# Eleven projections of a three-branch layer as full-precision matmuls, and a 160-column unit in 320-column products

**Profile.** How to read it: one execution, slowest core, us unless ns; L and a number is a source line. 1 busy time by engine, 2 the same in 40 slices (tenths; PEclk the granted TensorE clock), 3 DMA queues, 4 the chain that set the end, 5 groups by cost and what they waited for, 6 DMA issues and landing times.

```text
span 574.5 us, 8677 instructions; the slowest of 8 cores (562.8 to 574.5 us)
## 1 busy us (share of the span) xinstructions
PE 517.3 (90%) x3349; PEld 443.4 (77%) x3349; DVE 407.8 (71%) x755; ACT 292.4 (51%) x415; POOL 87.7 (15%) x103
## 2 busy tenths in 40 slices
...
GB/s 254 84 296 75 74 74 74 45 105 190 117 188 2 74 73 73 76 74 12 123 134 155 147 110 2 132 168 323 219 281 167 286 236 320 134 109 243 191 183 38
DMA packets 46921, 81.29 MB, mean 141 GB/s; under 512 B 26912, under 2 KB 27936, under 8 KB 46496
## 3 DMA queue, kind: packets, MB, share of 16 engines
...
HBM read 77.57 MB, written 3.15 MB: 140 GB/s over the span
## 4 chain that ended last, share of the span: by engine, by line
PE 42%; DVE 23%; issue 18%; ACT 9%; DMA 6%; POOL 2%; SPq 0%; DVEq 0%
PE acc L721 11%; PE acc L723 10%; PE acc L722 10%; DVE w_lo_sb L1305 4%; DMA w_raw_sb<-units 3%; DVE steps_sb L1399 3%; DVE steps_sb L1397 3%; DMA x_raw_sb<-x_t 2%; ACT w_hi_sb L1132 2%; DVE x_lo_sb L1305 2%; ACT area_sb L1224 2%; PE bank_t L744 2%; DVE mg_sb L1327 2%; PE bank_a L1008 1%; POOL rot_tmp_sb L664 1%
## 5 line engine op out<-in xcount | busy, mean ns | idle before, releaser
L1305 DVE TENSOR_TENSOR w_lo_sb<-w_raw_sb,w_hi_sb 128x1024 fp32r<-128x1024 f32 x90 | 113.8, 1279 | 48.9 <-ACT w_hi_sb L1132 48.1
L721 PE MATMUL acc<-w_hi_sb,x_hi_sb 128*128 128x256 f32 (+2 forms) x378 | 118.8, 314 | 17.1 <-DVE x_lo_sb L1296 12.2
L1132 ACT ACTIVATE w_hi_sb<-w_raw_sb 128x1024 fp32r<-128x1024 f32 x90 | 94.0, 1056 | 68.8 <-DMA w_raw_sb<-units 58.0
L722 PE MATMUL acc<-w_lo_sb,x_hi_sb 128*128 128x256 f32 (+2 forms) x378 | 115.0, 304 | 0.0
L723 PE MATMUL acc<-w_hi_sb,x_lo_sb 128*128 128x256 f32 (+2 forms) x378 | 114.8, 304 | 0.0
L721 PEld LDWEIGHTS acc<-w_hi_sb,x_hi_sb 128*128 128x128 f32 x378 | 74.4, 197 | 24.0 <-issue 14.1
L721 PE MATMUL acc<-x_hi_sb,w_hi_sb 128*128 128x512 f32 (+2 forms) x224 | 89.1, 398 | 0.0
L723 PE MATMUL acc<-x_hi_sb,w_lo_sb 128*128 128x512 f32 (+2 forms) x224 | 84.0, 375 | 0.0
L722 PE MATMUL acc<-x_lo_sb,w_hi_sb 128*128 128x512 f32 (+2 forms) x224 | 83.7, 374 | 0.0
L722 PEld LDWEIGHTS acc<-w_lo_sb,x_hi_sb 128*128 128x128 f32 x378 | 74.5, 197 | 2.6 <-issue 0.5
L723 PEld LDWEIGHTS acc<-w_hi_sb,x_lo_sb 128*128 128x128 f32 x378 | 74.4, 197 | 2.6
...
## 6 DMA issues: line engine op xcount, KB each, us to landing
...
```

The source lines that it names most:

```text
L721: mm(dst, left_hi, right_hi, start=first, stop=False, skip_group_check=True)
L722: mm(dst, left_hi, right_lo, start=False, stop=False, skip_group_check=True)
L1132: act.activation(w_h, w_r, ACT.Copy).then_inc(w_hi_done, 1)
L1305: dve.tensor_tensor(w_l, w_r, w_h.bitcast(F32), ALU.subtract).then_inc(w_split, 1)
```

**Timings so far.**

| | before |
|---|---|
| median of 3 runs | 574.82 us |
| profiled execution: time; span of its slowest core | 576.33 us; 574.5 us |
| spans of the 8 cores | 562.8 to 574.5 us |
| PE, DVE, ACT, POOL busy | 517.3, 407.8, 292.4, 87.7 us |
| splits of weights in the span: DVE `w_lo`/`x_lo` L1305; ACT L1132 | 90 + 32 of 1279 and 1236 ns; 1056 and 1053 ns |
| first matmul, released by VectorE's split of the first x tile | 10.99 us |
| DMA of the first x tile, on the chain of waits | 1.19 us, 7.31 long |

**Task.**

```python
def _layer(x, p_i, w_in, ...):                     # x is 1 x 1024 x 1024, float32
    h = x @ w_in
    (ra_q, ra_k, ra_v, ra_z, gd_qkv, gd_beta, gd_a, gd_z,
     ns_q, ns_kc, ns_vc, ns_ks, ns_vs, ns_kw, ns_vw, ns_gate, ns_z, merge) = _split(h, IN_SPLITS)
    ret = _retention(ra_q..., ra_k..., ra_v...)
    o_a = _group_norm(ret).reshape(B, S, RET_V).astype(x.dtype) * jax.nn.silu(ra_z)
    qkv = jax.nn.silu(_causal_conv(gd_qkv, conv_w))
    gdn = _gated_delta_net(gq..., gk..., gv..., beta, g)
    o_b = _rms_norm(gdn, gdn_norm_w).reshape(B, S, GDN_V).astype(x.dtype) * jax.nn.silu(gd_z)
    o_c = _nsa(ns_q, ns_kc, ns_vc, ns_ks, ns_vs, ns_kw, ns_vw, ns_gate, ...) * jax.nn.silu(ns_z)
    g_a, g_b, g_c = jnp.split(jax.nn.sigmoid(merge), 3, axis=-1)
    mixed = g_a * (o_a @ w_br_a) + g_b * (o_b @ w_br_b) + g_c * (o_c @ w_br_c)
    sub = mixed @ w_out
    ple = jax.nn.sigmoid(x @ w_ple_gate) * (p_i @ w_ple)
    return _layer_norm(ALPHA * x + sub + ple, ln_g, ln_b)
```

**Modification.**

1. `WHOLE`: eleven own groups (rz, gz, nz, m0 to m5, pg0, pg1; 44 of the 74 pieces) are multiplied as they were loaded, in full fp32, by an unsplit copy of the core's own x tile (`x_whole`, one more load of 512 KB). These pieces have no split on ScalarE and VectorE and hold their ring slot until TensorE has used them.
2. The unit `vs` (160 columns used) multiplies x_hi by [w_hi, w_lo] in one 320-column product and x_lo by w_hi in one of 160 columns; VectorE adds the two halves of the bank (`vsum`, in place of ScalarE's copy).
3. The own groups' order is free: pg0, ple0, pg1, ple1 now stand between the second branch's products and the third's. Event lists of all engines are new.
4. The x tiles of the first half are loaded and split in two pieces each, and seven matmuls on zeros (`warm`) are run first.

```diff
+WARM_UP = 7
-HALF_UNITS = ("rv0 gk0 gk1 vs gv0 gv1 rk0 cc kk rk1 rv1".split(),
+HALF_UNITS = ("rv0 gk0 gk1 vs gv0 kk gv1 rk0 cc rk1 rv1".split(),
-OWN_JOBS = "rq nq rz gz nz pg0 pg1 m0 m1 m3 m2 m4 m5".split()
+JOBS = "nq rq gz rz nz m3 m2 m0 m1 m4 m5 br00 br01 br10 br11 pg0 ple0 pg1 ple1 br20 br21 out0 out1".split()
+WHOLE = {n: "0123" for n in ("rz", "gz", "nz", "m0", "m1", "m2", "m3", "m4", "m5", "pg0", "pg1")}
...
+                if kind == "warm":
+
+                    pe.wait_ge(zeroed, 1)
+                    for n in range(WARM_UP):
+                        mm(bank_t[:], g_state[:, 0], flat(g_state), start=True, stop=True)
...
-                    if not shared(g):
+                    if not shared(g) and whole(u):
+
+                        pe.wait_ge(x_whole_loaded, 16)
+                        pe.wait_ge(own_loaded[slot_of(u)], 16 * (u // RING + 1))
+                        raw = ring_slot(w_raw, x_raw, u).rearrange("p (k n) -> p k n", n=HS)
+                    elif not shared(g):
...
+                    if name == "vs":
+
+                        both = w_both[:, :, 2 * (u % 2):2 * (u % 2) + 2].rearrange("p c s (k n) -> p c (s k) n", n=UC)
+                        for k in range(4 * j, 4 * j + 4):
+                            mm(bank[:, 0:2 * NVS].rearrange("p (c n) -> p c n", c=2), x_hi[:, what, k], both[:, :, k, 0:NVS],
+                               start=k == 0, stop=False, skip_group_check=True)
+                            last = mm(bank[:, 0:NVS], x_lo[:, what, k], hi[:, k, 0:NVS], start=False, stop=k == KD - 1, skip_group_check=True)
+                    elif shared(g) and by_rows:
...
+                    elif whole(u):
+                        for k in range(2):
+                            last = mm(bank, x_whole[:, 2 * j + k], raw[:, k], start=j == 0 and k == 0, stop=j == len(us) - 1 and k == 1,
+                                      skip_group_check=True)
...
-                    dve.wait_ge(x_hi_done, HT * half + t + 1)
-                    dve.tensor_tensor(x_lo[:, t], x_raw[:, t], x_hi[:, t].bitcast(F32), ALU.subtract).then_inc(x_split[half], 1)
+                    half, t, piece = ev[1:]
+                    dve.wait_ge(x_hi_done, 2 * HT + t + 1 if half else 2 * t + piece + 1)
+                    ks = x_part(half, piece)
+                    dve.tensor_tensor(x_lo[:, t, ks], x_raw[:, t, ks], x_hi[:, t, ks].bitcast(F32), ALU.subtract).then_inc(x_split[half], 1)
```

More of the change, by code:

```diff
@@ L88, in unit_groups, with to_vector @@
             u = len(units) - 1
[L89 to L108, removed]
+            whats = 1 if name == "vw" or (name == "kk" and half == 0) else HT if name == "vs" else 2
+            groups += [(name, half, b, (u,) * (2 if name == "vs" else 4)) for b in range(whats)]
+    for name in JOBS:
+        if name[:2] == "br":
+            own("br", (int(name[2]), int(name[3])), name, 2)
+        elif name[:3] in ("ple", "out"):
+            own(name[:3], int(name[3]), name, 1 if name[0] == "p" else 4)
+        else:
+            own(name, 0, name, 4)
+    return units, halves, groups
+UNITS, HALVES, GROUPS = unit_groups()
 NU = len(UNITS)
 OWN_FIRST = ((0, 1), (2, 3), (4, 5, 6))
+def to_vector(g):
+    return GROUPS[g][0] in ("br", "ple", "out")
+FREED = [sum(to_vector(e) == to_vector(g) for e in range(g + 1)) for g in range(len(GROUPS))]
 def shared(g):
@@ L127, with whole, x_part @@
             OWN_PART[_u] = (_g, _used, _ends)
+def whole(j):
+    name, part = HALVES[j].split(".")
+    return part in WHOLE.get(name, "")
+def x_part(half, piece):
+    return slice(0, KD) if half else slice(KD // 2 * piece, KD // 2 * piece + KD // 2)
 def slot_of(j):
@@ L135 @@
 PE_ORDER = """
[L136 to L147, removed]
+    warm p16 turn.0.0 p4 turn.0.1 p5 turn.0.2 p4 turn.0.3 p9 knT.0.0 p1 knT.0.1 p1 knT.0.2 p1 knT.0.3 p1 Dc.0 E.0 p1 G.0 p2
@@ new lines @@
+    turn.0.4 p3 E.1 turn.0.5 p1 G.1 p3 E.2 p1 turn.0.6 G.2 p1 E.3 turn.0.7 G.3 p19 RS.0.0 p13 RS.0.1 p5 Z.0.0 Z.1.0 U.0.0 U.1.0
+    W.0.0 Z.2.0 W.1.0 Z.3.0 U.2.0 W.2.0 Z.0.1 U.3.0 U.0.1 W.3.0 Z.1.1 V.0 U.1.1 Z.2.1 S.0 U.2.1 Z.3.1 p1 KS.1 U.3.1 p1 V.1 p1
+    S.1 p2 KS.2 p4 V.2 p1 S.2 p2 KS.3 p2 V.3 p1 S.3 turn.1.0 p1 turn.1.1 p3 turn.1.2 p3 turn.1.3 p9 knT.1.0 p1 knT.1.1 p1
+    knT.1.2 p1 knT.1.3 p1 turn.1.4 p3 Dc.1 E.4 p1 G.4 p4 E.5 turn.1.5 G.5 p2 E.6 p1 turn.1.6 G.6 p1 turn.1.7 E.7 p1 G.7 p1 E.8
@@ L148 @@
+    npT.3.1 p1 npT.3.2 ns2.3.0 no2.1 ns2.3.1 npT.1.2 p1 ns2.2.1 no2.0 ns2.2.2 noT.0 p1 ns2.3.2 noT.1 p1 ns2.2.0 p3 npT.4.0
+    npT.4.1 p4 npT.6.0 npT.6.1 p1 npT.6.2 npT.7.0 p1 npT.4.2 npT.5.0 p1 npT.7.1 npT.7.2 p2 no2.3 npT.5.1 p1 npT.5.2 p1 oT.1
+    no2.2 p1 noT.2 noT.3 p3 oT.2 p14 mT.0 mT.1 p8
 """
 ACT_ORDER = """
-    split.0.0 xs.0.0 split.0.1 xs.0.1 xs.0.2 xs.0.3 split.1.0 split.1.1 p2 split.2.0 p1 split.2.1 silu.0.0 p1 turn.0.0 silu.0.1
-    p1 turn.0.1 split.3.0 split.3.1 silu.0.2 p1 turn.0.2 silu.0.3 split.4.0 p1 turn.0.3 split.4.1 p1 kstd.0 prepB.0 split.5.0 p1
@@ L153 @@
[L153 to L161, removed]
@@ L170 @@
-    own_split.60 no2.2 npT.6.0 own_split.61 npT.7.1 npT.7.0 own_split.62 npT.6.2 npT.7.2 own_split.63 own_split.64 no2.3
-    own_split.65 oT.2 own_split.66 own_split.67 own_split.68 own_split.69 mT.0 own_split.70 mT.1 own_split.71 own_split.72
-    own_split.73
+    split.0.0 xs.0.0.0 xs.0.0.1 split.0.1 xs.0.1.0 xs.0.1.1 xs.0.2.0 xs.0.2.1 xs.0.3.0 xs.0.3.1 split.1.0 split.1.1 p2 split.2.0
+    p1 split.2.1 silu.0.0 p1 turn.0.0 silu.0.1 p1 turn.0.1 split.3.0 split.3.1 silu.0.2 p1 turn.0.2 split.4.0 p1 silu.0.3 p1
@@ new lines @@
+    split.4.1 turn.0.3 p1 kstd.0 p2 split.5.0 split.5.1 prepB.0 knT.0.0 knT.0.1 p1 knT.0.2 knT.0.3 Dc.0 E.0 split.6.0 split.6.1
+    silu.0.4 p1 silu.0.5 p1 split.7.0 E.1 split.7.1 silu.0.6 p1 E.2 split.8.0 silu.0.7 E.3 split.8.1 p2 split.9.0 p1 split.9.1
+    p2 split.10.0 split.10.1 p1 split.11.0 p1 split.11.1 xs.1.0.0 p1 xs.1.1.0 xs.1.2.0 xs.1.3.0 p1 Z.0.0 Z.1.0 Z.2.0 Z.3.0 Z.0.1
+    Z.1.1 V.0 Z.2.1 Z.3.1 p1 V.1 split.12.0 split.12.1 p1 silu.1.0 p1 V.2 silu.1.1 split.13.0 split.13.1 p1 V.3 turn.1.0
@@ new lines @@
+    turn.1.1 p1 silu.1.2 turn.1.2 split.14.0 p1 silu.1.3 p1 split.14.1 turn.1.3 p1 kstd.1 p2 split.15.0 split.15.1 prepB.1
+    knT.1.0 knT.1.1 p1 knT.1.2 silu.1.4 knT.1.3 split.16.0 split.16.1 p1 Dc.1 E.4 silu.1.5 p1 silu.1.6 E.5 split.17.0 split.17.1
+    silu.1.7 p1 E.6 E.7 p1 E.8 split.18.0 split.18.1 p2 nh.0 split.19.0 RkT.1 split.19.1 p1 nh.1 p2 split.20.0 split.20.1 p1
+    split.21.0 p1 split.21.1 p1 RkT.0 p1 Z.4.0 Z.5.0 split.22.0 split.22.1 Z.6.0 Z.7.0 vwT split.23.0 Z.4.1 Z.5.1 Z.6.1
@@ new lines @@
+    split.23.1 V.4 own_split.0 Z.7.1 own_split.1 p2 V.5 own_split.2 p1 own_split.3 p1 V.6 qsilu qT p1 own_split.4 own_split.5
+    own_split.6 own_split.7 qstd nqT V.7 qnT p1 qdT ncexp RqT ncT.0 ncT.1 O p1 ROstd p1 oT.0 p1 nexp.0 nexp.1 p1 nexp.2 nexp.3
+    npT.0.0 npT.0.1 ps npT.0.2 npT.1.0 p1 npT.1.1 npT.2.0 npT.2.1 npT.2.2 npT.3.0 npT.3.1 npT.3.2 no2.1 npT.1.2 p1 no2.0 nexp.4
+    p1 nexp.5 nexp.6 nexp.7 npT.4.0 p1 npT.4.1 own_split.44 npT.6.0 npT.6.1 own_split.45 npT.6.2 npT.7.0 own_split.46
@@ L173 @@
+    own_split.47 npT.4.2 npT.5.0 own_split.48 p1 npT.7.1 npT.7.2 own_split.49 own_split.50 own_split.51 no2.3 npT.5.1 npT.5.2
+    oT.1 no2.2 oT.2 own_split.56 p1 own_split.61 own_split.62 p1 own_split.63 own_split.64 own_split.65 own_split.66
+    own_split.67 mT.0 own_split.68 own_split.69 own_split.70 mT.1 own_split.71 own_split.72 own_split.73
 """
 DVE_ORDER = """
-    start split.0.0 xs.0.0 split.0.1 xs.0.1 xs.0.2 xs.0.3 split.1.0 split.1.1 split.2.0 conv.0.0 split.2.1 conv.0.1 conv.0.2
-    split.3.0 split.3.1 conv.0.3 split.4.0 knorm.0 split.4.1 prepA.0 knorm2.0 prepC.0 split.5.0 conv.0.4 split.5.1 conv.0.5 G.0
@@ L178 @@
[L178 to L185, removed]
@@ L196 @@
-    own_split.55 own_split.56 own_split.57 p1 own_split.58 oT.1 own_split.59 own_split.60 p1 noT.2 own_split.61 p1 own_split.62
-    own_split.63 own_split.64 noT.3 p2 oT.2 own_split.65 own_split.66 own_split.67 p1 own_split.68 p1 mT.0 own_split.69
-    own_split.70 mT.1 own_split.71 own_split.72 p1 own_split.73 p1
+    start split.0.0 xs.0.0.0 xs.0.0.1 split.0.1 xs.0.1.0 xs.0.1.1 xs.0.2.0 xs.0.2.1 xs.0.3.0 xs.0.3.1 split.1.0 split.1.1
+    split.2.0 conv.0.0 split.2.1 conv.0.1 conv.0.2 split.3.0 split.3.1 conv.0.3 vsum.0.0 vsum.0.1 split.4.0 split.4.1 vsum.0.2
@@ new lines @@
+    knorm.0 vsum.0.3 knorm2.0 prepA.0 split.5.0 prepC.0 split.5.1 conv.0.4 split.6.0 split.6.1 conv.0.5 turn.0.4 G.0 prepD.0
+    conv.0.6 split.7.0 split.7.1 G.1 turn.0.5 conv.0.7 turn.0.6 G.2 split.8.0 G.3 turn.0.7 split.8.1 rot.0.0.0 subst.0.0
+    subst.0.1 split.9.0 split.9.1 subst.0.2 subst.0.3 rot.0.0.1 subst.0.4 split.10.0 split.10.1 subst.0.5 rot.0.1.0 subst.0.6
+    subst.0.7 split.11.0 xs.1.0.0 split.11.1 rot.0.1.1 xs.1.1.0 RS.0.0 xs.1.2.0 RS.0.1 xs.1.3.0 U.0.0 U.1.0 W.0.0 W.1.0 U.2.0
@@ new lines @@
```

(77 more changed lines are left out.)

96 lines of the change are left out of this document (44 added, 52 removed).

**Estimate beforehand.** TensorE was taken to bound the shared stages before 360 us, TensorE and VectorE in turn the own stage. Unsplit groups +16, returned stalls -17, narrow unit -5 and start -2 gave about 8 us less: 567 us, range 555 to 579.

**After the run.** Change in run time: -0.84%.

| | before | after |
|---|---|---|
| median, same chip | 575.29 us (6 runs, 573.36 to 576.92) | 570.21 us (6 runs, 569.72 to 571.37) |
| ratio | | 0.9916, 95% interval 0.9893 to 0.9939 |
| profiled execution: span of the slowest core | 574.5 us | 567.9 us |
| median span of the eight cores | 566.4 us | 564.1 us |

The kernel is 0.84% faster, 4.8 us (3.5 to 6.2), against a forecast of 8. The 320-column products of the narrow unit stand for 5 us of that, give or take 2, and they pay in the new lists and not in the old ones. The start is worth between nothing and 2 us. The largest piece of the edit, the unsplit groups, gave nothing by itself.

A forecast was written before the change was run, and what follows sets the result against it.

The forecast's parts named there:

- the narrow unit's 320-column products: Shared stages: 320 columns take 0.145 us, so three products' 0.33 us becomes 0.255; 64 blocks save 5 us.
- where TensorE is full: Shared stages before 360 us: TensorE is the bound there, so the narrow unit's 5 us count as saved time.
- Price of the unsplit groups: Own stage, TensorE: full-precision products cost 0.86 us against 0.68 per 128-row block, adding 16 us over 88 blocks.
- Return from stalls: Own stage from 380 us: 16 to 18 us of TensorE's idle time and clock loss return.
- unsplit groups and order together: Own stage: price +16 us and return -17 us come out near zero, slightly ahead.
- the attention's chains as a rival: Most idle time belongs to attention chains and final transposes, not splits; only 5 us return.
- The start: Kernel start: half x tiles and warm-up bring the first product about 1 us earlier, at full clock; 2 us saved.
- The forecast's way to slower: Own stage: idle time belongs mostly to attention chains and final transposes; extra TensorE time stays, 579 us; slower given 0.16.
- The other worry: Unsplit pieces: TensorE stalls on weights, using 512 KB in 1.72 us, 305 GB/s against the 265 GB/s shown.

**Why the forecast had the right sign and too large a size.**

The forecast was 8 us faster (567 us, range 555 to 579). The measured ratio of 0.9916 is 4.8 us, 570.2 us.

- **Main cause of the outcome: the narrow unit's 320-column products, in the new order.** The forecast took 5 us for them: 64 pairs at 0.255 us in place of three products at 0.11. A pair measured 0.26 us. With three products put back into the new kernel it was 5.1 us slower, give or take 2, and level with the old one (574.2 us, ratio 1.0005). The sum was right partly by luck: the 320 columns took 0.19 us where 0.145 was forecast, and the 160 behind them 0.07 where 0.11 was. The condition "where TensorE is full" was not looked into, and the saving came through in the new order only. The same unit alone in the old order made the kernel 4.1 us slower (577.9 us, ratio 1.0072). There VectorE's norm of the keys comes right behind the unit and got reductions of 0.49 us in and ahead of it, four in each half, one of which has to wait for TensorE; TensorE then waited for the normed keys (2.68 us at one place that had no wait before). In the new kernel TensorE has 8.3 us of work between the unit and the place where it needs these keys, in the old one 5.6. That this is what makes the saving pay is read from the traces; it was not run by itself. VectorE was busy 18.86 of the 20 us from 60 to 80 in the kernel before, which could have warned.
- **Price of the unsplit groups, 16 us.** Right: two full-precision instructions for 128 rows cost 0.86 us and the three rounded ones 0.68, and the work summed from starts rose by 16.0 us.
- **Return from stalls, 16 to 18 us; unsplit groups and order together 1 us ahead.** The return measured 15.8 us: between 380 and 540 us the lost time fell from 30.3 to 14.5 us. With only the groups unsplit, in the old order, the kernel took 575.5 us (ratio 1.0017, 0.9993 to 1.0041): nothing won, nothing lost. Whether the new order then won its 1 us is not settled. Taking the narrow unit (5.1) and the start (2.1) from the 4.8 us leaves a loss of 2.4, give or take 2.5; the same sum with the median core's span over all executions (3.8 us won in all, 3.1 by the narrow unit, none by the start) leaves a gain of 0.7. The traces show changes both ways: at the end TensorE waits 4.6 us for the last transposes, 2.0 before, but a wait of 2.7 us for the split of the attention's output is gone; and the time lost before 380 us rose by 5.7 us, 2.1 of it in the first 45, where the new start stands.
- **What the stalls were.** The forecast put the stalls of the own stage down to splits of weights and left the attention's chains as a rival. On the slowest core before, from 340 us on, TensorE waited 7.8 us for splits of pieces and 10.3 for the attention, its output and the last transposes. With the same relief but the old price (three rounded products of other data, 16 us less work) the new kernel was only 2 to 4 us faster (566.7 us): 16.2 us of lost time came back although no split was left for these groups. Up to 6.5 of those are the clock, since the cores spent 13.4 us of that stage at half clock, 0.5 in the new kernel and 8.5 in the old one. With the price and the splits both kept in the old order it was 9.5 us slower (583.6 us). So the old stage has no room for both the splits and the full-precision work, and the new one does not shrink by leaving out both. So price and return cancelled for a reason that the forecast had only in part, and that they did so to within 1 us is partly luck.
- **The start, 2 us.** 2.1 us by the ratios, give or take 2; none by the median core's span (563.5 us with and without it). The trace shows why little is kept: the wait before the first product, less the warm-up's own 6.0 us, is 3.2 us shorter, but 2.5 us more are then lost before 45 us, with a wait of 2.11 us for the weights' split right behind the first twelve products.
- **The forecast's way to slower, 579 us,** was that the idle time belongs to the attention's chains and stays beside the extra TensorE work. The chains do hold a good part of it, but the extra work went into time that was lost before, and the stage kept its length. The other worry, that weights would be needed at 305 GB/s, did not come true: 288 and 304 GB/s were moved in the densest stretches of 20 us, and TensorE shows no wait for a load of weights.
- **What the size was short of.** The forecast's 8 us had 5 for the narrow unit, 2 for the start and 1 for groups and order; 5.1, 0 to 2, and about nothing within 2.5 us either way were measured. No single one of these is shown to be the missing 3 us.
- **The profiled spans of the slowest cores flatter the change:** 574.5 to 567.9, 6.6 us, but median core 566.4 to 564.1 in the same profiles, and 567.3 to 563.5 over all executions. In the kernel before the slowest core had 26 us at half clock, the others 14 to 24.
